# Weight slots that lie side by side are loaded two by one transfer

### What is the reference?

```python
h = rms_norm(x, attn_norm)
q, k, v, f_logit, u, cv, cb, cc, g = split(h @ w_in)
y_a = forgetting_attention(q, k, v, f_logit, b_forget) @ w_proj_attn   # 8 heads of 64
y_b = multiscale_pool(u, pool_w, pool_scale) @ w_proj_pool
y_c = short_gated_conv(cv, cb, cc, conv_w) @ w_proj_conv
gates = sigmoid(g + b_gate)                                            # 3 x 1024
x = x + (gates[0] * y_a + gates[1] * y_b + gates[2] * y_c) @ w_out
h = rms_norm(x, ffn_norm)
a, b = split(h @ w_gate_up)                                            # 2 x 2816
x = x + (silu(a) * b) @ w_down
out = rms_norm(x, final_norm)
```

### Which lines change?

From the twelfth load on, two loads that follow each other, are of one weight and go to two neighbouring slots of the ring become one transfer, unless one of them is among the last seven. `PAIRS` holds the first of each such two: loads 13, 16, 18, 20, 22, 24, then 28 to 38 by twos, 41, 44 to 52 by twos, and 56 to 62 by twos, 22 in all. The transfer waits until both slots are free, counts on the semaphore of the first slot, and whoever reads either slot waits for that. Load 12 goes to the last slot of the ring, and loads 26, 40 and 54 to the late slot, so they stay single, as do the loads left over beside them.

```diff
--- before.py
+++ after.py
@@ -27,6 +27,7 @@
 CORES = 8
 SLOTS = 13
 SLOT = 2048
+SINGLE_FIRST, SINGLE_LAST = 11, 6
 JOIN = 2 * SLOTS
 EPS = 1e-6
 NEG_INF = -1e30
@@ -249,9 +250,19 @@
         def split_place(b):
             return slice(b % SPLITS * AW, (b % SPLITS + 1) * AW)
 
+        PAIRS = set()
+        for n in range(SINGLE_FIRST, len(PLAN) - SINGLE_LAST - 1):
+            (what, i, _), (what_next, _, _) = PLAN[n:n + 2]
+            if n - 1 not in PAIRS and what == what_next and slot_of(n + 1) == slot_of(n) + 1 < SLOTS:
+                PAIRS.add(n)
+
+        def lead(n):
+
+            return n - 1 if n - 1 in PAIRS else n
+
         def landed_count(n):
 
-            return 16 * sum(slot_of(m) == slot_of(n) for m in range(1, n + 1))
+            return 16 * sum(slot_of(m) == slot_of(n) for m in range(1, n + 1) if m == lead(m))
 
 
         landed = [sem(f"landed{s}") for s in range(SLOTS + 1)]
@@ -350,7 +361,7 @@
             sp.dma_start(x_t[:, 4 * S:DB * S], dram["x_rest"][:, 0:4 * S]).then_inc(x_in[4], 16)
             sp.dma_start(table[:], dram["table"]).then_inc(table_in, 16)
             for n, (what, i, cols) in enumerate(PLAN):
-                if n == 0:
+                if n == 0 or lead(n) != n:
                     continue
                 if n == JOIN:
                     sp.wait_ge(sums_done, 1)
@@ -359,6 +370,13 @@
                 elif n >= SLOTS:
 
                     sp.wait_ge(*freed(n - SLOTS - (n > JOIN)))
+                if n in PAIRS:
+                    if n >= SLOTS:
+                        sp.wait_ge(*freed(n + 1 - SLOTS - (n + 1 > JOIN)))
+                    both = ring[:, slot_of(n) * SLOT:(slot_of(n) + 2) * SLOT].rearrange("p (b c) -> p b c", b=2)
+                    sp.dma_start(both[:, :, 0:cols], dram[what][i:i + 2, :, :].rearrange("b p c -> p b c")
+                                 ).then_inc(landed[slot_of(n)], 16)
+                    continue
                 pieces = LAST_PIECES.get(n, ((landed[slot_of(n)], 0, cols),))
                 for done, at, width in pieces:
                     sp.dma_start(slot_cols(what, i, at, width), dram[what][i, :, at:at + width]).then_inc(done, 16)
@@ -428,7 +446,7 @@
         def _(pe):
             def wait_slot(what, i):
                 n = INDEX[what, i]
-                pe.wait_ge(landed[slot_of(n)], landed_count(n))
+                pe.wait_ge(landed[slot_of(lead(n))], landed_count(lead(n)))
 
             def halves(bank, what, blocks, width, lhs, onto=False, part=None):
 
@@ -738,7 +756,7 @@
                     if n == 0:
                         act.wait_ge(first_in[k], 16)
                     else:
-                        act.wait_ge(landed[slot_of(n)], landed_count(n))
+                        act.wait_ge(landed[slot_of(lead(n))], landed_count(lead(n)))
                     if b >= SPLITS:
 
                         act.wait_ge(w_used, b - SPLITS + 1)
```

### What did one profiled run look like?

How to read it: one execution, slowest core, us unless ns; L and a number is a source line. 1 busy time by engine, 2 the same in 40 slices (tenths; PEclk the granted TensorE clock), 3 DMA queues, 4 the chain that set the end, 5 groups by cost and what they waited for, 6 DMA issues and landing times.

```text
span 234.6 us, 2480 instructions; the slowest of 8 cores (232.2 to 234.6 us)
## 1 busy us (share of the span) xinstructions
PE 193.0 (82%) x1001; PEld 97.3 (41%) x1001; DVE 76.1 (32%) x138; ACT 56.5 (24%) x97; POOL 20.5 (9%) x33
## 2 busy tenths in 40 slices
PE   0599999989999799999999889995758647556782
PEld 0477676336356588854453433331112212111221
DVE  0598855695067742044812311010001001000002
ACT  3876106421077624003430010300101001000002
POOL 7469220000000000000000000000000000000000
PEclk9999999999999999999999999999999999999998
DMA  7999999999999999999999999999999999999951
GB/s 198 295 305 355 338 328 351 330 338 334 355 330 338 345 344 328 321 332 341 337 334 338 341 344 346 348 332 345 344 346 335 328 325 336 342 331 348 292 186 45
DMA packets 11707, 75.23 MB, mean 321 GB/s; under 512 B 1312, under 2 KB 1696, under 8 KB 3888
## 3 DMA queue, kind: packets, MB, share of 16 engines
q1 hardware_dynamic: 11696, 75.07, 95.6%
HBM read 74.80 MB, written 0.26 MB: 320 GB/s over the span
## 4 chain that ended last, share of the span: by engine, by line
issue 39%; PE 36%; DMA 16%; ACT 2%; DVE 2%; POOL 2%; SPq 1%; POOLq 0%; ACTq 0%; DVEq 0%
PE bank L439 15%; DMA ring<-in_k 12%; DMA x_all<-in_x_rest 5%; PE bank L449 5%; PE bank L452 5%; PE bank L451 5%; PE bank L605 2%; POOL squares_sum L405 1%; ACT x_hi L730 1%; PE bank L623 1%; PE bank L635 1%; PE bank L470 1%; DVE w_lo L879 1%; ACT w_hi L745 1%; PE bank L647 1%
## 5 line engine op out<-in xcount | busy, mean ns | idle before, releaser
L439 PE MATMUL bank<-ring,h_t 128*64 128x512 f32 (+1 forms) x176 | 38.0, 566 | 12.8 <-DMA ring<-in_b 7.9
L439 PE MATMUL bank<-ring,win_t 128*64 128x512 f32 x128 | 28.6, 596 | 0.0
L439 PEld LDWEIGHTS bank<-ring,h_t 128*64 128x64 f32 x176 | 11.4, 136 | 37.9 <-issue 15.5
L706 PE MATMUL bank<-ring,hidden_t 128*64 128x512 f32 x76 | 18.7, 602 | 10.0 <-DMA ring<-in_down 9.9
L449 PE MATMUL bank<-w_hi,x_hi 128*128 128x512 f32 x32 | 14.1, 441 | 9.2 <-DVE w_lo L879 9.2
L1135 DVE SCALAR_TENSOR_TENSOR hidden<-bank,stat,silu 128x512 f32<-128x512 f32 (+1 forms) x3 | 2.1, 707 | 53.1 <-PE bank L439 53.1
L879 DVE SCALAR_TENSOR_TENSOR w_lo<-ring,x_all,w_hi 128x512 fp32r<-128x512 f32 x16 | 13.3, 857 | 11.7 <-ACT w_hi L745 11.7
L439 PEld LDWEIGHTS bank<-ring,win_t 128*64 128x64 f32 x128 | 8.7, 137 | 16.3 <-issue 16.2
L706 PEld LDWEIGHTS bank<-ring,hidden_t 128*64 128x64 f32 x76 | 5.2, 135 | 22.6 <-issue 20.5
L451 PE MATMUL bank<-w_lo,x_hi 128*128 128x512 f32 x32 | 13.4, 420 | 0.0
L449 PE MATMUL bank<-x_hi,w_hi 128*128 128x512 f32 x32 | 12.5, 392 | 1.1 <-DVE w_lo L879 1.1
(11 more groups left out here) (179 smaller groups left out, 240.5 us busy)
## 6 DMA issues: line engine op xcount, KB each, us to landing
ring<-in_gate SPq DMA_DIRECT2D x12, 1024.0 KB, 30.9
ring<-in_a SPq DMA_DIRECT2D x8, 1024.0 KB, 25.5
ring<-in_down SPq DMA_DIRECT2D x8, 1024.0 KB, 31.4
ring<-in_b SPq DMA_DIRECT2D x7, 1024.0 KB, 28.4
ring<-in_proj SPq DMA_DIRECT2D x5, 1024.0 KB, 34.5
ring<-in_qcb SPq DMA_DIRECT2D x4, 1024.0 KB, 19.9
ring<-in_cvcc SPq DMA_DIRECT2D x4, 1024.0 KB, 24.9
ring<-in_out SPq DMA_DIRECT2D x4, 1024.0 KB, 36.1
```

The costliest lines, as they stand in the source:

```text
L439: mm = nc.tensor.matmul(banks[bank][half_rows(a), 0:width], lhs(k), slot_cols(what, k // 2, (k % 2 * 2 + a) * width, width), start=k == 0 ...
L706: mm = nc.tensor.matmul(banks[DOWN_BANK][half_rows(a), :], hidden_t[:, (2 * j + m) * T:(2 * j + m + 1) * T], slot_cols("down", j, m * D + ...
```

### What were the times without the change?

| | |
|---|---|
| time, median of 3 runs | 239.55 us (238.83 to 240.08) |
| the profiled execution's own time | 236.41 us |
| its span (slowest of 8 cores; all: 232.2 to 234.6) | 234.6 us |
| TensorE matmul busy | 193.0 us (82%) |
| VectorE, ScalarE, GpSimd busy | 76.1, 56.5, 20.5 us |
| time of the queue's packets, share of 16 engines' span | 95.6% |
| moved by DMA | 75.23 MB, mean 321 GB/s |
| granted TensorE clock, by core | 0.994 to 1.000 |

### Did it help?

The edit cost 1.2% of the run time.

The change makes the kernel slower: 241.59 us (median of 18 runs, 240.37 to 244.03) against 238.78 us for the kernel before (18 runs, 237.02 to 240.59), a ratio of 1.0124 with a 95% interval of 1.0097 to 1.0150. The profiled execution took 241.82 us, its span is 240.0 us.

A forecast was written before the change was run, and what follows sets the result against it. The prediction took the stream of weights, with DMA engines always busy, to bound the kernel. From 239.55 us it took 1.1 us for 22 fewer completions, with delays hidden, giving 238.5 us, range 236.2 to 241.0.

The forecast's parts named there:

- The kernel is bound by its stream of weights.: From 142 to 197 us: DMA engines always busy at 339 to 342 GB/s, TensorE 41.9 of 55 us; the last bytes set the end.
- Some 6 us less still leaves the queue full.: Second half: shortest median from issue to landing is 22.7 us, so some 6 us less opens no hole in the stream.
- The delay at both ends of a slot: Pairs are asked for once the second slot is free, used once both are in: some 3.1 us each, not reaching the end.
- 22 completions go, about 1.1 us.: Weight stream: 22 completions fewer on each engine, 352 small packets gone, 0.05 us saved each, about 1.1 us.
- The 3 GB/s between the stretches with larger and smaller loads: The 768 KB stretch at 339 against 342 GB/s: if all a cost per transfer, some 0.1 us; part taken as noise.
- The strongest way to slower: Paired loads: rows read in turn from two blocks 1 MB apart, 2% slower, costing 2.6 us: 241.1 us; slower overall 0.21.
- The tail: Last seven loads stay single; TensorE needs under 2 us for a slot, so it has caught up by the end.

### Why was the prediction wrong?

The prediction said 238.5 us, 1.1 us less than before, with a range of 236.2 to 241.0 us; the time was 241.59 us, 2.8 us more than the 238.78 us of the kernel before. The main cause is that TensorE was late, a term that the prediction didn't have. At a granted clock of 0.81 from 20 to 172 us it began `out` at 149.7 to 150.8 us instead of 131.1 to 132.8, gave its slots back as late, and left the queue without transfers to work on: from 120 to 155 us the stream carried 292.8 GB/s instead of 340.5, which is 4.9 us of stream, and the cores at that clock ended at 238.0 us, those at full clock at 234.4. Where the clock fell 30 us later, the same change cost 0.2% (1.0021, 0.9995 to 1.0047). The kernel with single loads loses by such a lag too, but less: where its cores had the low clock and the time was 239.24 us they ended 1.6 us after those at full clock, in the changed kernel 3.6 us after. That the paired loads make the difference is the likely reading and not shown at equal lag.

- **"The kernel is bound by its stream of weights."** This held at full clock and is why a hole in it shows in the end. In the stretch that lost the time, at the low clock, TensorE was busy for 5.00 of 5 us in each window and the DMA share fell to 0.62. There the transfers waited for TensorE.
- **"Some 6 us less still leaves the queue full."** This is the step that failed. It took the shortest time from issue to landing, 22.7 us, as the queue's stock of work and set some 6 us of delay against it. But 22.7 us was the stock at a full clock on all eight cores of a single profiled execution, and the sum had no term for the clock. That execution took 236.41 us, while the three times of the kernel before were 238.83 to 240.08: the profile was of a quicker execution than those that were timed. In the profile of the change the same `b` load was asked for at 135.1 us and not at 118.8, so the lag alone takes some 16 of the 22.7 us (worked out), and it landed 10.2 us after its issue. With the clock falling at 50 us, two cores with joined loads had 12.2 and 11.4 us, two with single loads (which the readers waited for two by two) 12.1 and 10.2, and the stream stayed full in all four. So most of the stock goes by the lag and not by the pairs. That lag alone is enough for some loss was shown with single loads: with 80 extra matmuls ahead of `gate0`, which put the start of `out` at 149 to 150 us, two cores at full clock fell to 309 and 315 GB/s in the same stretch and ended 3.3 and 4.4 us late; there the lag came at once, by 67 us, which is harsher than a low clock.
- **The delay at both ends of a slot.** The first load of a pair is asked for once the second slot is free too, and used once both are in; the forecast gave 3.1 us to each and took both as harmless. With the late use alone the ratio was 0.9992 (0.9954 to 1.0030), so that end cost nothing that could be measured. With the late asking alone it was 1.0019 (0.9997 to 1.0040), which is no clear loss either; both were run with the clock falling at about 50 us. When TensorE was 15 us late, a core whose pairs were asked for and used together, as two transfers each, fell to 233 GB/s from 130 to 135 us. The asking end is thus the likely one once the stock is low, but it was not run alone at such a lag.
- **"22 completions go, about 1.1 us."** The packets went (960 under 512 B, 352 fewer), the gain didn't. It came out the other way: from 60 to 120 us, where no hole disturbs them, four profiles with joined transfers carry 335.8 to 336.4 GB/s, six with single ones 338.1 to 339.8. That is 0.9% less. At full clock the change ended 0.5 us later than the kernel before (234.0 against 233.5 us). The 3 GB/s between the stretches with larger and smaller loads were taken, in part, for a cost per transfer; no run shows such a cost.
- **The strongest way to slower** was named as engines that read rows in turn from two blocks 1 MB apart, 2% more slowly, 241.1 us. The joined transfers do run at a lower rate, but by under half of that. Whether the order of the rows makes it wasn't tried. That the time came out near 241 us is luck for this rival: most of it came from the late TensorE.
- **The tail.** The single loads at the end did what was said. TensorE waits for `down` in six places, 7.3 us in sum, and ends right behind the last piece, with the joined loads as well.

How the 2.8 us divide is worked out, not shown: 0.5 us from the joined transfers at any clock, and 2.0 us as what the change loses at the low clock beyond the kernel before (3.6 less 1.6 us, from two occasions), 2.5 in all. The medians give much the same: the change took 241.59 us with the early fall of the clock and 237.54 with the late one, 4.1 us apart, the kernel before 238.78 and 236.68, 2.1 us apart. What stays open is the share of the pairs at exactly the lag of the profile of the change, since there is no trace of a kernel with single loads whose clock falls at 20 us without extra matmuls.

The Trainium skill's page "DMA: Bandwidth & Descriptors" has, in the section "Measured (HBM→SBUF, 128 partitions, SWDGE, issued from GpSimd)", 341 GB/s for 1 MB and 425 for 16 MB with the other core of the pair idle, and says that with both cores of an HBM domain streaming each gets roughly half, about 358 GB/s. By the first two figures a larger transfer should have been faster; this case's traces don't show that for a full queue, 339 GB/s single and 336 joined. They agree with the shared limit as a ceiling: over 60 us no core of these profiles had more than 342 GB/s.

### What carries over to other kernels?

A buffer ring's slack has to be read at the lowest clock that the chip may grant, not at that of one profile: here the stock of 23 us at full clock was 7.5 to 10.2 us where the clock fell to 0.81 early and 10 to 12 us where it fell late, with single loads as with pairs, and under the earliest fall of the clock the change showed in the time. A profile whose own time is 3 us under the median of the timed runs is a sign that the conditions were others. Joining transfers of 1 MB in a stream that already kept the queue full saved nothing here, and it takes slack out of the ring at the asking end; the using end was free. And before a difference of one per cent is explained, compare the spans of cores at the same granted clock, over all runs: that separated the 3.6 us of the low clock from the 0.5 us of the transfer itself.

### What did the runs show of the hardware?

- The clock of 0.81 is neither of the two levels of 1.2 and 2.4 GHz, and it came at different times on different occasions with the same work: at 18 to 22 us on all cores in the profile of the change that took 241.82 us and on six in the profile with 80 extra matmuls, at 50 to 60 us on two to four cores in four others, and in the profile of the kernel before not at all. TensorE was busy for 4.00 of the 4 us before the early fall and for 9.27 of the 10 us before the late one, on the cores looked at. It ended at 172 to 180 us or after 210 us. The Trainium skill's page "TensorE: Matmul & The Clock Gate", in the section "Seeing it yourself", has such a third level, 13/16 or 1.95 GHz, as a limit of peak current once a third core of a die runs dense matmuls. The traces agree with the level (0.81). They differ in the extent: the page says that it takes the whole die, here it went by neighbouring pairs of cores. In the profile of the kernel whose pairs were sent as two transfers, cores 2 and 3 were at 0.81 from 55 us while cores 0 and 1 of the same die were at 1.00.
- In the kernels whose readers wait for both of a pair, the cores without the 0.81 have mean clocks of 0.96 to 0.98, in the kernel before and with the late asking alone 0.99 to 1.00. Core 2 of the change, in its profile of 237.15 us, shows where that comes from:

```profile
165.00:175.00 10.00, 6.52 (x30) 1.78 (x26) 0.00 (x0) 0.69 (x1) 0.00 (x0) 1.00 0.98 331
175.00:185.00 10.00, 7.87 (x28) 2.61 (x30) 0.75 (x1) 0.60 (x1) 0.00 (x0) 0.66 0.99 336
```

After waits for `b` of up to 3.5 us each (four, 9.0 us in sum) the mean clock of ten us is 0.66, on the way to the level of 1.2 GHz, and the matmuls behind the longest of them take 1057 ns at the median, up to 1112, instead of 592. With single loads the same waits come as eight of at most 1.8 us, and the clock stays at 1.00. It cost nothing that could be measured: with the late use alone the full-clock cores had a mean clock of 0.97 too, and ended at 233.6 us, those of the kernel before at 233.4.
- While twenty-six extra matmuls with 16 rows of the array in use ran one behind the other (with one of the kernel's own 10.82 us without a gap on one core), the mean granted clock from 50 to 60 us was 0.50 to 0.79. While eighty that use the whole array ran in the same place (18.43 us without a gap), it stayed at 1.00 on the two cores that hadn't the 0.81.
